# Hybrid encoder layer on eight cores: transposes moved to DMA, and the first projections taken tile by tile

**Profile.** One profiled execution on the slowest core, in us unless ns is written; L12 is line 12 of the kernel. 1 busy time (PEld: TensorE's weight loads), 2 busy tenths in 40 slices (PEclk: granted clock), 3 DMA queues, 4 the chain that ended last, 5 costly groups with the idle time before them and its releaser, 6 DMA issues.

```text
span 2432.4 us, 57705 instructions; the slowest of 8 cores (2415.1 to 2432.4 us)
## 1 busy us (share of the span) xinstructions
PE 2221.1 (91%) x20964; PEld 1684.6 (69%) x20964; DVE 1020.6 (42%) x2265; ACT 1443.7 (59%) x3053; POOL 458.2 (19%) x713
## 2 busy tenths in 40 slices
PE   4799999799999899999999987799998898999999
PEld 3687887555555686666666666688877755776688
DVE  4655555587777730000000014434455466602222
ACT  3453444587887437999999962125345464449800
POOL 0000000167777730000000000000000057600000
PEclk9999999899999999999999999999999999999999
DMA  8562441567676333333333348642212131110056
GB/s 213 134 116 53 74 86 36 167 214 233 238 239 213 53 70 70 70 62 70 62 70 71 70 104 276 211 124 74 72 53 73 56 114 62 58 66 1 9 180 195
DMA packets 77334, 268.34 MB, mean 110 GB/s; under 512 B 8960, under 2 KB 54272, under 8 KB 54400
## 3 DMA queue, kind: packets, MB, share of 16 engines
q0 software_dynamic: 12336, 117.48, 22.2%
q1 hardware_dynamic: 46288, 130.38, 16.4%
q10 hardware_dynamic: 18432, 16.79, 2.0%
HBM read 324.42 MB, written 50.33 MB: 154 GB/s over the span
## 4 chain that ended last, share of the span: by engine, by line
PE 55%; ACT 17%; DMA 11%; issue 8%; DVE 7%; POOL 1%; DVEq 0%; ACTq 0%; SPq 0%; POOLq 0%
PE psB L897 19%; PE psA L897 18%; ACT PT L681 10%; PE psA L937 7%; PE psB L950 7%; DMA xf<-xall 5%; ACT xb L637 3%; DVE xb L714 2%; PE psA L872 2%; DMA y<-ysb 2%; DMA xf<-xloc_p 2%; PE psB L904 1%; PE psA L913 1%; DMA ws<-w_grp 1%; PE psA L925 1%
## 5 line engine op out<-in xcount | busy, mean ns | idle before, releaser
L681 ACT ACTIVATE PT<-psA,negc 128x1536 bf16<-128x1536 f32 x448 | 619.5, 1512 | 4.1 <-PE psA L937 2.6
L897 PE MATMUL psA<-ws,xnT 128*128 128x256 bf16 x3584 | 436.2, 276 | 2.2 <-issue 0.5
L897 PE MATMUL psB<-ws,xnT 128*128 128x256 bf16 x3584 | 431.2, 274 | 2.9 <-DMA ws<-w_grp 2.5
L950 PEld LDWEIGHTS psB<-VAE,PT 128*128 128x128 bf16 (+1 forms) x5248 | 330.3, 97 | 122.7 <-issue 28.9
L897 PEld LDWEIGHTS psA<-ws,xnT 128*128 128x128 bf16 x3584 | 345.9, 99 | 52.0 <-issue 9.2
L950 PE MATMUL psB<-VAE,PT 128*128 128x129 bf16 (+1 forms) x5248 | 375.8, 220 | 6.2 <-DVE OE L839 5.6
L897 PEld LDWEIGHTS psB<-ws,xnT 128*128 128x128 bf16 x3584 | 343.7, 98 | 44.4 <-issue 4.3
L937 PE MATMUL psA<-QTA,KAT 128*128 128x512 bf16 (+1 forms) x1312 | 360.0, 379 | 6.5 <-ACT PT L681 5.2
L839 DVE COPY OE<-psB 128x516 f32<-128x516 f32 x32 | 22.3, 696 | 677.6 <-PE psB L950 677.6
L654 ACT ACTIVATE junk<-wk 128x128 bf16<-128x128 f32 x612 | 184.0, 301 | 199.5 <-DVE wk L768 190.8
L637 ACT ACTIVATE xb<-xf 128x2048 bf16<-128x2048 f32 x94 | 179.6, 1910 | 166.1 <-PE psA L872 41.1
(11 more groups left out here) (96 smaller groups left out, 2560.4 us busy)
## 6 DMA issues: line engine op xcount, KB each, us to landing
xf<-xall SPq DMA_DIRECT2D x64, 1024.0 KB, 5.4
ws<-wbf POOLq DMA_DIRECT2D x39, 1024.0 KB, 5.9
wbf<-w_grp POOLq DMA_DIRECT2D x32, 1024.0 KB, 8.0
ws<-w_grp POOLq DMA_DIRECT2D x25, 1024.0 KB, 8.6
y<-ysb ACTq DMA_DIRECT2D x128, 128.0 KB, 4.8
xf<-xloc_p SPq DMA_DIRECT2D x14, 1024.0 KB, 6.5
xf<-xloc_s SPq DMA_DIRECT2D x10, 1024.0 KB, 6.8
rope<-rope_p SPq DMA_DIRECT2D x65, 128.0 KB, 5.3
```

What stands on the lines that cost most here:

```text
L681: ins = ACTE.activation(out=PT[p][:, 0:512 * n].rearrange("p (a n) -> p a n", a=n), in_=psA[:, 3 * tri:3 * tri + n, :], func=ACT.Exp, bias ...
L897: ins = PE.matmul(proj_bank(pu)[:, 0:n], lhsT=lhs, rhs=w[:, c, :], start=(c == 0), stop=(c == 15))
L950: ins = PE.matmul(pso(j), lhsT=pt[:m, i * 512 + j * 128:i * 512 + (j + 1) * 128], rhs=VAE[:m, vpos(s, c), g, 0:129], start=(s["u"] == 0 an ...
```

**Old kernel.**

| what | value |
|---|---|
| time, median of 3 runs | 2437.78 us (2431.53 to 2463.53) |
| the profiled execution's own time, and its span | 2433.54 us, 2432.4 us |
| PE (matmul) busy | 2221.1 us, 91% |
| DVE, ACT, POOL busy | 1020.6 us (42%), 1443.7 us (59%), 458.2 us (19%) |
| chain of waits, share of the span | PE 55%, ACT 17%, DMA 11%, issue 8%, DVE 7% |
| PE busy from 60 to 80 us and from 80 to 100 us | 11.79 and 13.80 us of 20 |
| DVE busy from 80 to 100 us | 17.31 us of 20 |
| DMA from 1435 to 1600 us | 37.56 MB, 228 GB/s |
| DMA from 1460 to 1480 us | busy share 0.97, 323 GB/s |
| DVE waiting for the turned tile, `xnT` L756, from 1435 to 1600 us | 20.8 us in 10 waits |

**Task.**

```python
def encoder_layer(h, norm_w, w_in, ..., w_out, rope_tabs):
    u = rms_norm(h, norm_w) @ w_in
    qa, ka, va, za, qb, kb, vb, zb = split(u)
    qa = apply_axial_rope(rms_norm(qa, q_norm_a), rope_tabs)
    ka = apply_axial_rope(rms_norm(ka, k_norm_a), rope_tabs)
    ya = global_gqa(qa, ka, va) * silu(za)
    qb, kb = rms_norm(qb, q_norm_b), rms_norm(kb, k_norm_b)
    yb = neighbourhood_attention(qb, kb, vb, rpb) * silu(zb)
    return h + concat([ya, yb]) @ w_out
```

**Change tried.**

- The rows of s are scaled by DVE with the norm's row in one operation, and a DMA transpose from SP's queue writes them into `xnT`; there is no PE transpose and no DVE copy for them. The steps are spread over four ticks for each tile, one tick to each unit of the output projection.
- The gated outputs of each head pair (`zt`, 8 in all) and the global outputs (`ot`, one for each head and half of the queries, 32 in all, issued as each is finished) are turned by DMA transposes from SP's queue. `ZGB` and `OGA` are laid out by head for this.
- In the first head pair of p, keys and values of a tile are projected one after the other, two items for each step of the norm, with the key transposes six items behind. Four weight buffers serve the first four groups.

```diff
     def issue():
         if len(loaded) < len(groups):
-            i = len(loaded) % 2
+            i = len(loaded) % (4 if len(loaded) < 4 else 2)
...
+    def xt(it):
+        if it.get("src"):
+            i = it["x"] % 2
+            P.add("xt", it, **{f"dxt{i}": 16})
+            xT[it["slot"]] = (f"dxt{i}", P.get(f"dxt{i}"))
...
+        if by_tile:
+            n = seq["slots"] + 1
+            items = [it for pair in zip(items[:n], items[n:2 * n]) for it in pair] + items[2 * n:]
+            yield from pipe(items, [(6, qtr), (0, pj), (4, qtok), (1, ev), (1, kst), (6, qcp)])
+            return
         yield from pipe(items, [(3, qtr), (0, pj), (1, ev), (1, kst), (2, qtok), (3, qcp)])
...
-        o = {"src": "ZGB", "hp": hp, "pair": P.num("pair") % 2, "pfree": marks["out"]}
-        P.add("tr", {**o, "og": P.get("og")}, xtr=1)
-        o["xtr"] = P.get("xtr")
-        P.add("trev", o, **{f"pr{o['pair']}": 1})
-        free["xtr"][hp % 2] = P.get("xtr")
+        P.add("zt", {"hp": hp, "pfree": marks["out"]}, **{f"dzt{hp % 2}": 16})
+        free["zt"][hp % 2] = P.get(f"dzt{hp % 2}")
...
+                i = P.num("ot") % 4
+                P.add("ot", {**it, "og": P.get("og"), "i": i}, **{f"dot{i}": 16})
...
-        for h2 in range(4):
-            o = {"src": "OGA", "h2": h2, "pair": P.num("pair") % 2}
-            P.add("tr", {**o, "og": P.get("og")}, xtr=1)
-            o["xtr"] = P.get("xtr")
-            P.add("trev", {**o, "pv_at": P.get("pv")}, **{f"pr{o['pair']}": 1})
...
-        yield from pipe(items, [(0, load), (3, tr), (3, trev), (2, sc), (1, sq)])
+        if ticks == 1:
+            yield from pipe(items, [(0, load), (3, tr), (3, trev), (2, sc), (1, sq)])
+        else:
+            spread = [it if n == 0 else {} for it in items for n in range(ticks)]
+            P.add("nrow", {}, dnr=16)
+            yield from pipe(spread, [(8, xt), (6, sc), (4, sq), (0, load)])
...
-        gen = bproj(seq, 0)
+        gen = bproj(seq, 0, p)
         if p:
             for i, _ in enumerate(norms(seq)):
                 if i == 6:
                     P.add("rpb", {}, dcr=16)
+                if i == 8:
+                    issue()
+                    issue()
+                    hold[0] = False
                 if i >= 4:
                     next(gen)
+                    next(gen)
...
-            gen = norms(SEQS[1])
+            gen = norms(SEQS[1], 4)
         else:
             gen = iter(())
-        for i, _ in enumerate(outproj(seq)):
-            if i % 4 == 3:
-                next(gen, None)
+        for _ in outproj(seq):
+            next(gen, None)
...
+                elif kind == "xt":
+                    x = s["x"]
+                    sp.wait_ge("xb", x + 1)
+                    sp.wait_ge("proj", s["pfree"])
+                    SP.dma_start_transpose(out=xnT[:, s["slot"], :, :], in_=xbs[x % 2][:]).then_inc(sem[f"dxt{x % 2}"], 16)
+                elif kind == "zt":
+                    hp = s["hp"]
+                    sp.wait_ge("og", at("og"))
+                    sp.wait_ge("proj", s["pfree"])
+                    SP.dma_start_transpose(out=OTB[:, 2 * hp:2 * hp + 2, :].rearrange("p h (b t) -> p (h b) t", b=8),
+                                           in_=ZGB[hp % 2][:].rearrange("p h n -> p (h n)")).then_inc(sem[f"dzt{hp % 2}"], 16)
+                elif kind == "ot":
+                    sp.wait_ge("og", s["og"])
+                    SP.dma_start_transpose(out=OTA[:, s["h"], s["qc"] * 512:(s["qc"] + 1) * 512].rearrange("p (j t) -> p j t", j=4),
+                                           in_=OGA[:, s["h"], s["qc"] * 512:(s["qc"] + 1) * 512]).then_inc(sem[f"dot{s['i']}"], 16)
...
+                    if s["src"][0] == "s":
+                        dv.wait_ge("dnr", 16)
+                        DVE.scalar_tensor_tensor(out=xbs[i][:], in0=xfs[i][:], scalar=st[i][:, 2:3], in1=normr[:], op0=ALU.mult, op1=ALU.mult).then_inc(sem["xb"], 1)
...
                         if s["what"] == "out":
-                            pe.wait_ge("pr0", s["ot"][0])
-                            pe.wait_ge("pr1", s["ot"][1])
+                            for name, value in s["ot"]:
+                                pe.wait_ge(name, value)
```

More of the change, by code:

```diff
@@ L77, in cast @@
         cast_at[g] = P.get("dcast")
+    hold = [True]
     def issue():
         if len(loaded) < len(groups):
-            i = len(loaded) % 2
+            i = len(loaded) % (4 if len(loaded) < 4 else 2)
             g = groups[len(loaded)]
@@ L88, in next_w @@
     def next_w(g):
-        while len(loaded) < used[0] + 2 and len(loaded) < len(groups):
+        while not hold[0] and len(loaded) < used[0] + 2 and len(loaded) < len(groups):
             issue()
@@ L185, in make_plan, with bproj @@
     r_free = [{}]
-    free = {"sc": [0, 0], "pv": [0, 0], "xtr": [0, 0], "pr": [(0, 0), (0, 0)]}
-    def bproj(seq, hp):
+    free = {"sc": [0, 0], "pv": [0, 0], "zt": [0, 0], "pr": [(0, 0), (0, 0)]}
+    def bproj(seq, hp, by_tile=False):
         P.add("ones_b", {"hp": hp, "pv_at": P.get("pv")})
@@ L197, in bproj @@
                               "what": {"K": "qk", "Q": "qk", "V": "v", "Z": "z"}[name[0]], "g": {"K": 3, "Q": 2}.get(name[0], 0) if name[0] in "KQ" else None,
-                              "sc_free": free["sc"][hp % 2], "pv_free": free["pv"][hp % 2], "xtr_free": free["xtr"][hp % 2]})
+                              "sc_free": free["sc"][hp % 2], "pv_free": free["pv"][hp % 2], "zt_free": free["zt"][hp % 2]})
+        if by_tile:
[3 more added lines that the diff above has]
+            return
         yield from pipe(items, [(3, qtr), (0, pj), (1, ev), (1, kst), (2, qtok), (3, qcp)])
@@ L304, in aattn @@
                 cast(todo.pop(0))
-        for h2 in range(4):
-            o = {"src": "OGA", "h2": h2, "pair": P.num("pair") % 2}
-            P.add("tr", {**o, "og": P.get("og")}, xtr=1)
-            o["xtr"] = P.get("xtr")
-            P.add("trev", {**o, "pv_at": P.get("pv")}, **{f"pr{o['pair']}": 1})
     def outproj(seq):
-        ot = (P.get("pr0"), P.get("pr1"))
+        ot = [(name, P.get(name)) for name in ("dot0", "dot1", "dot2", "dot3", "dzt0", "dzt1")]
         items = []
@@ L400, in build_program @@
     normw_t = dram("normw_t", [128, 16])
+    normw_r = dram("normw_r", [1, D])
     gains = dram("gains", [1, 512])
@@ L439, in build_program @@
         wkv = place("wkv", [128, 16, 512], BF16, o_og)
+        ws += [place(f"ws{i}", [128, 16, 256], BF16, o_og + 8192 * (i - 2)) for i in (2, 3)]
         o_x = area(25600)
@@ L451, in build_program @@
         QTB = [place(f"QTB{i}", [128, 2, 1024], BF16, o_r + 21760 * i + 13440) for i in range(2)]
-        ZGB = [place(f"ZGB{i}", [128, 8, 256], BF16, o_r + 21760 * i + 17536) for i in range(2)]
+        ZGB = [place(f"ZGB{i}", [128, 2, 1024], BF16, o_r + 21760 * i + 17536) for i in range(2)]
         BIAS = [place("BIAS0", [128, 5, 2, 768], BF16, o_x), place("BIAS1", [128, 5, 2, 768], BF16, o_r + 43520)]
-        OTA = place("OTA", [128, 8, 1024], BF16, o_r + 43520)
+        OTA = place("OTA", [128, 8, 1024], BF16, o_x)
+        xfs = [place(f"xfs{i}", [128, D], F32, o_r + 21760 + 8192 * i) for i in range(2)]
+        normr = place("normr", [128, D], F32, o_r + 51712)
+        xbs = [place(f"xbs{i}", [128, D], BF16, o_r + 43520 + 4096 * i) for i in range(2)]
         rpbt = place("rpbt", [128, 3720], F32, o_r + 43520)
@@ L472, in build_program @@
         psB = es.enter_context(nc.psum_tensor("psB", [128, 2, 512], F32))
-        names = ["dcast", "dcr", "sh", "wsc", "dqr", "gq", "dc", "dcp", "ini", "iniA", "dwk", "xst", "xb", "xtr", "pr0", "pr1", "tx0", "tx1", "proj", "ev0", "ev1", "vev", "qst", "qp", "qr",
+        names = ["dnr", "dcast", "dcr", "sh", "wsc", "dqr", "gq", "dc", "dcp", "ini", "iniA", "dwk", "xst", "xb", "xtr", "pr0", "pr1", "tx0", "tx1", "proj", "ev0", "ev1", "vev", "qst", "qp", "qr",
                  "qt", "ttr", "tcp", "sc", "bex", "pv", "rl", "og", "asc", "oev"]
-        names += [f"{n}{i}" for n in ("dxf", "dw", "dbias") for i in range(2)] + [f"{n}{i}" for n in ("drope", "dxr", "dout") for i in range(4)]
+        names += [f"{n}{i}" for n in ("dxf", "dxt", "dbias", "dzt") for i in range(2)] + [f"{n}{i}" for n in ("drope", "dxr", "dout", "dw", "dot") for i in range(4)]
         sem = {n: es.enter_context(nc.semaphore(n)) for n in names}
@@ L511, in rows, with row_bufs @@
             return src[t * 128:(t + 1) * 128, :]
+        def row_bufs(s):
+            return (xfs, xbs) if s["src"][0] == "s" else (xf, xb)
         def qk_dst(s):
@@ L533, in sync_program @@
                     sp.wait_ge("pr1", s["bias_free"][1])
-                    SP.dma_start(out=xf[i][:], in_=rows(s)).then_inc(sem[f"dxf{i}"], 16)
+                    if s["src"][0] == "s":
+                        sp.wait_ge("pv", at("pv"))
+                    SP.dma_start(out=row_bufs(s)[0][i][:], in_=rows(s)).then_inc(sem[f"dxf{i}"], 16)
+                elif kind == "nrow":
```

(47 more changed lines are left out.)

2 lines of the change are left out of this document (1 added, 1 removed).

**Effect.** Slower: a run takes 1.3% more time than it did.

The changed kernel took 2466.24 us, median of 5 runs (2460.93 to 2562.85). Against the kernel before, the ratio is 1.0133, 95% interval 1.0106 to 1.0160: about 32 us slower. The ratio leaves out executions in which the cores of one die ran at a lower granted clock; the medians of raw runs contain some of them, so ratios are compared here, not medians. The profiled execution took 2466.24 us (span 2465.2 us on its slowest core, 2432.4 us before).

What follows compares the result with a forecast made beforehand. PE was taken to bound most of the kernel; gains of 17 + 20 + 11 + 4 = 52 us led to 2385 us, 8 times in 10 between 2350 and 2428.

Steps and rivals of the forecast that it cites:

- Start: First projections of p: value tiles, projected one by one, fall into PE's idle time; 17 us of a 22.7 us block gained.
- 22.7 us block of values: Before the change, 13 value tiles followed the keys as one dense block, from 103.48 to 126.19 us.
- the tiles will come a little slower: Start: DVE, 87% busy, must also copy the values out, so only 17 us of the 22.7 were taken.
- Output projection of the first sequence: Output projection of p: PE transposes and DVE waits go, 34 us at most for ten tiles; 20 us taken as gain.
- DVE's 2.33 us waits: Output projection of p: a turned tile's copy on DVE holds back the add that frees the next bank, 2.33 us.
- part of the stretch: Output projection of p: loads and stores pace some of it, 37.56 MB at 323 GB/s being 116 us of 155.
- Gated outputs: Turned gated outputs: they cost PE 9.2 us and 3.0 us of waiting; 11 us gained by turning them by DMA.
- Their transposes are off the path: Gated outputs: the DMA transposes were taken to lie off the path, giving the 11 us gain.
- Global outputs: Turn of 7.5 us, replaced by a last DMA landing of 5 to 6 us: 2 us per sequence, 4 in all.
- The other side: Ten slow DMA transposes, 15 us each on SP's queue, stretch output projection by 90 us, end near 2500; slower by over 2% 0.09.

**Why the prediction was wrong.**

The forecast was 2385 us, 52 us less, from four gains: 17 us at the start, 20 in the output projection of the first sequence, 11 from the gated outputs, 4 from the global outputs. The kernel became 1.33% slower (interval 1.06% to 1.60%), about 32 us. The main cause is that turning tiles by DMA isn't free here: each 128x2048 tile in bf16 becomes some 2,110 packets of under 512 bytes, takes 4 to 5 us of all sixteen DMA engines, and does so where loads were already dense. The second cause is a new lockstep of PE and DVE in the first head pair, which is about as large: with the eviction moved alone the ratio was 1.0047, with the row tiles turned on PE alone 1.0050. With the eviction moved and the row tiles and gated outputs turned on PE again, the kernel took 0.9971 of the time before.

- **Start: 17 us of gain forecast, 8.8 us of loss measured.** The idle time of PE was there, and so was the 22.7 us block of values to put into it. The step that failed was "the tiles will come a little slower" by DVE's added work. DVE's busy share wasn't the point; its order was. The eviction of a value tile stood behind the copy and the scaling of the next row tile, PE waited 2.74 us for it and then DVE 2.52 us for PE, and a tile took 7.4 us instead of 4.8. With the value's eviction moved one step forward and nothing else, the period was 4.8 us and the start 140.4 us: 9 us less than before, and 17.8 less than in the changed kernel. So the 17 us were too many even without the lockstep: the rows' loads limit the start next (one wait of 15.1 us for rows on one core).

- **Output projection of the first sequence: 20 us of gain forecast, 16.5 us of loss measured.** The PE transposes and DVE's 2.33 us waits did go. The forecast priced the DMA side by bytes at 323 GB/s (37.56 MB, read from 165 us, 10 longer than the stretch) and allowed for "part of the stretch" to be paced by it. The term that was mis-sized is the transposes' share of the engines. SP's queue moved 7.8 MB more in the stretch, 24 us at 323 GB/s, but took 36 us more of all sixteen engines (38.9% of 158 us on one core before, 57.0% of 171 on one after). In the dense part the DMA share rose from about 0.8 at 250 to 262 GB/s to 0.99 to 1.07 at 241 to 301 GB/s, DVE's adds waited 66.8 us for residual loads (1.2 us before), and the stretch took 171.0 us instead of 154.5. With the row tiles and their norm steps put back on PE it took 161.7, so these ten transposes cost 9.3 us net. With only the residual loads moved to another queue it took 165.9 us at a DMA share of 1.1: waiting behind a transpose in the queue (2 to 10 us each) is a part, about 5 us, and the full engines look the larger one. The last 7 us stand at the head of the stretch, where the first residuals come 13 to 16 us late; which of the loads that start together there is to blame wasn't isolated.

- **Gated outputs: 11 us of gain forecast, about 2 us of loss measured.** "Their transposes are off the path" was the step that failed. (The two terms, 9.2 us of PE work and 3.0 of waiting, add up to 12.2; the forecast took 11.) No one waits for the turned tile, but in the first sequence its packets share the DMA engines with what PE does need. On one core a weight load took 37.9 us instead of 11.8, the engines moved 57 GB/s while fully busy, and PE stood 9.55 us in the middle of a group of matmuls until a 16 KB packet of its instructions landed; on the slowest core PE also waited 7.21 us for weights. The stretch became 5.2 us longer on the median core and up to 14 us longer at the slow end (309 to 317 us before, 312 to 331 after). With the gated outputs turned on PE it took 314.6 us (310 to 319), and these stops were gone on all eight cores. In the second sequence, where the DMA engines were busy about a quarter of the time and not half, the same change won about 3 us. Since the slowest core sets the time, this scatter is most of why the profiled execution lost 33 us when its median core lost 22.

- **Global outputs: 4 us of gain forecast.** The gaps did shrink by 4.5 and 4.6 us, more than forecast, and the wait for the last landing, 5.1 to 5.5 us, was judged well at 5 to 6. What was missing is that part of the time is given back: PE, idle instead of transposing, starts the second projection below its full clock (0.72 and 0.94 in two windows of 10 us, where it had 0.83 and 1.00), and its first sixteen matmuls take 1.6 us longer. With the global outputs turned on PE again the two gaps grew by 9.4 us and the two projections shrank by 3.9, so some 5 us are left on the median core, near the 4 that were forecast. The whole time doesn't show them: 1.0129 against the changed kernel's 1.0133, within what runs differ by. The other half of the 4.0 us by which the second projection grew has no cause shown.

- **The other side.** The forecast named slow DMA transposes as the way to a slower kernel and gave slower by over 2% 0.09. It held for the direction; for the ten row tiles the price, 15 us each, was too high: they landed in 9.5 us (median) and held SP's queue 5.4, and the stretch grew by 16.5 us, not 90. The gated outputs of the first sequence, which it left out, took longer than that price, 28 to 37 us (each core's median), and 13 to 15 us in the second.

The Trainium skill, page Advanced Engine Details and Errata, section X-Bar Transpose (TRN2), says that "TRN2 transpose DMAs are as fast as regular DMAs". In quiet stretches the landing times agree: a quarter tile of 128 KB landed in 3.8 us, a plain load of 128 KB of the second sequence's tables in 3.9. In the output projection the trace doesn't agree: a turned tile of 512 KB landed in 9.5 us and a plain load of 1,024 KB in 7.6. Nor does it in the engines' time: with only the global outputs turned by DMA, 512 KB took 3.4 us of all sixteen engines, where plain transfers of SP's queue move that in 1.6 (130.38 MB in 399 us). Where a page and a measurement differ, the measurement decides.

**What to carry to other kernels.**

Price a DMA transpose by engine time and packets (here 3.4 us of all sixteen engines for 512 KB in quiet stretches and up to 5 on average among dense loads), and ask what on the path shares the engines with it, even if nothing waits for the turned tile: a load, or the engines' own instructions. A stop in the middle of a group of matmuls, where the program waits for nothing, points to the latter. Before work is moved into an engine's idle time, follow the order of the hand-overs on both engines: an eviction that stands behind the next tile's copy makes two half-busy engines wait for each other. And a gap that is shortened by taking work out of PE can come back as a lower clock and later loads at the head of the next stage.

**What the runs showed of the hardware.**

Transposes and a weight load that casts to bf16, side by side, slowed each other far below what either does alone: for 30 us, 0.46 MB of transposes held 51.9% of the engines' time and 1.21 MB of weights 48.8%, 57 GB/s in all. For 1 MB that is 34 us of engine time for transposes, where the global outputs took 6.4 in quiet stretches, and 12 us for weights, where the same queue took 5.9 in the same stretch before (57.3% of 30 us for 2.92 MB). Why they do so wasn't isolated. Meanwhile PE ran out of instructions: of its stops of over 1 us without a releaser in this stretch, 2 to 10 us long, all seven in the changed kernel ended 1.3 to 1.6 us after a 16 KB packet of the instruction queue landed. None of that length was seen before the change, nor with the gated outputs turned on PE. A transpose also held SP's queue itself for 2.1 to 9.6 us in the output projection (median 5.4), where a plain load of a row tile held it 0.56 us.
